# A hybrid decoder layer on eight cores: output units between the last key units, the norm's rows later, memory in quarters

## The diff under test

The 206 units and all their products stay. What moves or changes:

- **Order of units.** `out` 0 to 3 follow `k` 13, `out` 4 to 7 follow `k` 14, `out` 8 to 11 follow `v` C1 0, `out` 12 to 15 follow `mv` 0. `mk` and `mv` alternate around the `xq` units. `mk` units now hold four contraction tiles for all four heads, as `mv` units do.
- **Rows later.** SP issues the 4 MB of `rows` and the first bias tables after unit 10 (`v` B 0) and no longer before unit 6. The product that spreads the norm stands in `v` B 0 after its third quarter. The values of C0 are copied unscaled and scaled later by POOL. Head pair 0 moves from `v` B 0 to `v` B 1, pairs 1 to 3 one host on.
- **Memory in quarters** of 0.5 MB, two after `v` C1 0 and two after `v` C1 1, split by ACT and DVE in four heavy units.
- **Ring.** One slot less is kept (odd keys get a tile of their own), so the ring has slots 12 to 23; two of them hold rows until `v` B 1 is done.
- **Norm of C** is applied to the result of `out` 8 to 15 in the token layout, when it is added to `h`; the sum of `out` 0 to 7 is added before.
- **Start.** PE runs 20 products of constants first; `gains` come first on SP's queue; ACT loads the table of the root first.

```diff
-    plan += [("k", FIRST_C1 + i) for i in range(4)]
-    for i in range(4):
-        plan += [("v", V_C1, i), ("out", 2 * i), ("out", 2 * i + 1)]
-    plan += [("mk", n) for n in range(X_HEADS)] + [("mv", 0)]
-    plan += [("out", i) for i in range(8, KT)] + [("mv", 1)]
-    plan += [("xq", i) for i in range(4)] + [("mv", 2), ("mv", 3)] + [("xo", i) for i in range(X_HEADS)]
+    plan += [("k", FIRST_C1), ("k", FIRST_C1 + 1)] + [("out", i) for i in range(4)]
+    plan += [("k", FIRST_C1 + 2)] + [("out", i) for i in range(4, 8)] + [("k", FIRST_C1 + 3)]
+    plan += [("v", V_C1, 0)] + [("out", i) for i in range(8, 12)] + [("v", V_C1, i) for i in range(1, 4)]
+    plan += [("mk", 0), ("mv", 0)] + [("out", i) for i in range(12, KT)] + [("mk", 1)]
+    plan += [("xq", i) for i in range(4)] + [("mv", 1), ("mk", 2), ("mk", 3), ("mv", 2), ("mv", 3)]
+    plan += [("xo", i) for i in range(X_HEADS)]
...
-HOST = {AT["v", V_B, n]: n for n in range(FIRST_B)}
+HOST = {AT["v", V_B, n + 1]: n for n in range(FIRST_B - 1)}
+HOST[AT["k", FIRST_B]] = FIRST_B - 1
...
-A_HI, A_LO, VALUES_B, KEEP0, KEEP1, W_HI, RING0 = 0, 4, 8, 9, 10, 11, 13
+A_HI, A_LO, VALUES_B, KEEP, W_HI, RING0 = 0, 4, 8, 9, 10, 12
+MEM_SLOT = (0, 4, 1, 5)
...
                 if u == AT["v", V_A, 0]:
+                    for dst, src in ((ident, identity), (pair, pairs), (sink, sinks)):
+                        sp.dma_start(dst[:, :], src).then_inc(tables_landed, 16)
+                if u == AT["v", V_B, 0] + 1:
                     for b in range(KEY_BLOCKS):
                         sp.dma_start(row_at[b], rows[b]).then_inc(rows_landed[b], 16)
...
+                if step == ("v", V_B, 0):
+                    for b in range(KEY_BLOCKS):
+                        sum_rows(b)
+                    act.wait_ge(rows_summed, KEY_BLOCKS)
+                    root(N_KEY, rstd_col[:, :KEY_BLOCKS], rstd_col[:, :KEY_BLOCKS], D_MODEL)
+                    act.dma_start(row_at[KEY_BLOCKS], rows[KEY_BLOCKS]).then_inc(rows_landed[KEY_BLOCKS], 16)
+                    act.dma_start(tokens[:, KT * OWN:], x_own).then_inc(own_landed, 16)
                 if split_beside(v):
                     split_hi(split_beside(v))
...
-                if step == ("k", 0) and t == 3:
+                if step == ("v", V_B, 0) and t == 2:
                     pe.wait_ge(spread_ready, 1)
                     mm(ps[:, 6, :], ones[:, :], probs[:, :], start=True, stop=True).then_inc(spread_done, 1)
...
+            for _ in range(WARM_UP):
+                mm(ps[:, 7, :P], ones[:, :], ones[:, :], start=True, stop=True)
```

More of the change, by code:

```diff
@@ L152 @@
 RING = ring_slots()
-MEM_LOAD_AT = min(u for u in range(UNITS) if RING[u][1] > C1_DONE[1])
+MEM_SPLIT_AT = {AT["v", V_C1, 2]: 0, AT["v", V_C1, 3]: 1, AT["mk", 0]: 2, AT["mv", 0]: 3}
+MEM_LOAD_AT = {min(u for u in range(UNITS) if RING[u][1] > C1_DONE[i]): i for i in range(2)}
 def split_at(u):
@@ L221, in build @@
         rstd_h = small[:, 2:3]
+        rstd_c = small[:, 3:4]
         half_sums = small[:, 4:6]
@@ L349, in _ @@
         def _(sp):
+            sp.dma_start(gain[:, :], gains).then_inc(gain_landed, 16)
             for u in range(UNITS):
@@ L399, in _ @@
                                         lo_quarter[i][:, :, :OWN].bitcast(F32), ALU.add).then_inc(own_ready, 1)
+            pool.wait_ge(norm_ready, N_KEY)
+            pool.wait_ge(v_by_act, V_BY_ACT[V_C0])
+            pool.wait_ge(v_by_dve, V_BY_DVE[V_C0])
+            for b in range(len(V_BANKS[V_C0])):
+                last = nc.gpsimd.tensor_scalar(values_c0[:, b, :], values_c0[:, b, :], rstd_col[:, b:b + 1], None, ALU.mult)
+            last.then_inc(c0_scaled, 1)
+            pool.wait_ge(c0_scaled, 1)
             for n in range(ATTENTIONS):
@@ L484, in square_h @@
                     act.wait_ge(h_squared, 2 * stage + b + 1)
-            act.dma_start(gain[:, :], gains).then_inc(gain_landed, 16)
             act.wait_ge(consts_set, 1)
+            nc.scalar.activation(spare, eps, ACT.Sqrt)
             act.wait_ge(gain_landed, 16)
@@ L492, in _ @@
                 kind = step[0]
+                if step == ("v", V_B, 0):
[5 more added lines that the diff above has]
+                    act.dma_start(tokens[:, KT * OWN:], x_own).then_inc(own_landed, 16)
                 if split_beside(v):
                     split_hi(split_beside(v))
[L495 to L498, removed]
                 if step == ("v", V_A, 0):
[L500 to L506, removed]
                     copy_values(V_C0, AT["v", V_C0, 3])
-                if step == ("k", 0):
+                if step == ("v", V_B, 0):
                     copy_values(V_A, None)
@@ L999, in part @@
                 if kind == "mk":
-                    for k in range(4 * t, 4 * t + 4):
-                        pe.wait_ge(a_lo_done, KT + k + 1)
-                        last = product(ps[:, 6 + step[1] % 2, :MEM_LEN], hi[:, tile_of(k)], lo[:, tile_of(k)],
-                                       mem_hi[k], mem_lo[k], k == 0, k == KT - 1)
+                    k = 4 * step[1] + t
+                    pe.wait_ge(a_lo_done, KT + k + 1)
+                    for head in range(X_HEADS):
+                        at = slice(t * WIDE + head * P, t * WIDE + (head + 1) * P)
+                        last = product(ps[:, 6 + head // 2, head % 2 * MEM_LEN:(head % 2 + 1) * MEM_LEN], hi[:, at], lo[:, at],
+                                       mem_hi[k], mem_lo[k], k == 0 and head % 2 == 0, k == KT - 1 and head % 2 == 1)
                     return last
```

240 lines of the change are left out of this document (130 added, 110 removed).

## The computation

```python
a = rmsnorm(h, norm_mix)
h = h + hybrid_mixer(a, w_in, sinks, gain_a, gain_b, gain_c, w_out)
#   proj = a @ w_in -> qa, ka, va, qb, kb, vb, qc, kc, vc; attention A, B and C (16 pairs of heads)
#   y = concatenate([rmsnorm(oa, gain_a), rmsnorm(ob, gain_b), rmsnorm(oc, gain_c)]); return y @ w_out
mem_n = rmsnorm(mem, norm_mem)
h = h + memory_cross_attn(rmsnorm(h, norm_xattn), mem_n, wq, wk, wv, wo)
h = h + swiglu(rmsnorm(h, norm_ffn), w_gate, w_up, w_down)      # D_FF = 5632
return rmsnorm(h, norm_final)
```

## Baseline

| | us |
|---|---|
| median of 3 runs | 805.01 (803.72 to 805.6) |
| the profiled execution, its own time | 802.54 |
| span of its slowest core (core 6) | 800.8 |
| spans of the 8 cores | 796.3 to 800.8 |

### One profiled run, no edit

One profiled execution on the slowest core, in us unless ns is written; L12 is line 12 of the kernel. 1 busy time (PEld: TensorE's weight loads), 2 busy tenths in 40 slices (PEclk: granted clock), 3 DMA queues, 4 the chain that ended last, 5 costly groups with the idle time before them and its releaser, 6 DMA issues.

```text
span 800.8 us, 7898 instructions; the slowest of 8 cores (796.3 to 800.8 us)
## 1 busy us (share of the span) xinstructions
PE 653.4 (82%) x3414; PEld 383.5 (48%) x3414; DVE 157.8 (20%) x253; ACT 150.1 (19%) x207; POOL 14.6 (2%) x43
## 2 busy tenths in 40 slices
PE   4956999999999999999999986565756665766665
PEld 3736877777889986695753321111111111112311
DVE  3424223232335532551320000000000000000001
ACT  4328242221323331530312000000000000000001
POOL 0100000100000000000000000000000000000000
PEclk9986999999999999999999999999999999999999
DMA  8999994443664328999999999999999999999996
GB/s 232 295 340 341 339 317 166 164 178 115 223 234 172 126 106 282 330 342 345 349 319 346 345 352 322 345 347 348 343 331 343 345 350 320 347 345 348 340 327 233
DMA packets 38050, 234.00 MB, mean 292 GB/s; under 512 B 4480, under 2 KB 6272, under 8 KB 11136
## 3 DMA queue, kind: packets, MB, share of 16 engines
q1 hardware_dynamic: 35280, 227.43, 83.3%
q10 hardware_dynamic: 2736, 6.07, 2.3%
HBM read 232.96 MB, written 0.52 MB: 292 GB/s over the span
## 4 chain that ended last, share of the span: by engine, by line
PE 48%; DMA 44%; SPq 5%; ACT 2%; DVE 1%; issue 0%; ACTq 0%; DVEq 0%
DMA slot_raw<-stream 44%; PE ps L815 11%; PE ps L817 10%; PE ps L816 10%; PE ps L943 6%; PE ps L949 4%; PE ps L962 3%; SPq L380 2%; PE ps L834 1%; PE ps L821 1%; SPq L360 1%; PE ps L852 1%; ACT slot_raw L437 1%; SPq L362 0%; ACT slot L433 0%
## 5 line engine op out<-in xcount | busy, mean ns | idle before, releaser
L815 PE MATMUL ps<-slot 128*128 128x512 f32 (+2 forms) x480 | 182.7, 381 | 27.5 <-DVE slot L615 16.0
L962 PE MATMUL ps<-slot_raw,own 128*64 128x512 f32 x640 | 153.2, 612 | 57.8 <-DMA slot_raw<-stream 57.6
L816 PE MATMUL ps<-slot 128*128 128x512 f32 (+2 forms) x480 | 172.7, 360 | 0.0
L817 PE MATMUL ps<-slot 128*128 128x512 f32 (+2 forms) x480 | 172.6, 360 | 0.0
L943 PE MATMUL ps<-slot_raw,bias 128*64 128x512 f32 x352 | 86.5, 605 | 46.7 <-DMA slot_raw<-stream 46.7
L962 PEld LDWEIGHTS ps<-slot_raw,own 128*64 128x64 f32 x640 | 42.0, 138 | 166.6 <-DMA slot_raw<-stream 95.1
L815 PEld LDWEIGHTS ps<-slot 128*128 128x128 f32 x480 | 93.1, 194 | 50.1 <-issue 21.3
L816 PEld LDWEIGHTS ps<-slot 128*128 128x128 f32 x480 | 93.1, 194 | 11.2 <-issue 1.0
L817 PEld LDWEIGHTS ps<-slot 128*128 128x128 f32 x480 | 92.8, 193 | 10.7
L615 DVE TENSOR_TENSOR slot<-slot_raw,slot 128x2048 fp32r<-128x2048 f32 x30 | 68.6, 2287 | 46.1 <-ACT slot L433 46.1
L943 PEld LDWEIGHTS ps<-slot_raw,bias 128*64 128x64 f32 x352 | 22.5, 136 | 107.0 <-DMA slot_raw<-stream 70.9
(11 more groups left out here) (119 smaller groups left out, 258.1 us busy)
## 6 DMA issues: line engine op xcount, KB each, us to landing
slot_raw<-stream SPq DMA_DIRECT2D x200, 1024.0 KB, 32.1
slot_raw<-stream SPq DMA_DIRECT2D x24, 256.0 KB, 18.8
slot_raw<-rows SPq DMA_DIRECT2D x3, 1024.0 KB, 22.9
slot_raw<-x_keys SPq DMA_DIRECT2D x2, 1024.0 KB, 21.3
slot_raw<-rows ACTq DMA_DIRECT2D x2, 1024.0 KB, 13.9
slot_raw<-mem SPq DMA_DIRECT2D x2, 1024.0 KB, 10.8
bias<-bias_table ACTq DMA_DIRECT2D x8, 192.0 KB, 2.9
slot_raw<-x_keys SPq DMA_DIRECT2D x4, 256.0 KB, 7.1
```

Of the source, the lines that this page charges most:

```text
L815: mm(dst, l_hi, r_hi, start=start, stop=False)
L816: mm(dst, l_hi, r_lo, start=False, stop=False)
L817: return mm(dst, l_lo, r_hi, start=False, stop=stop)
L962: return mm(ps[half_of(t % 2), bank, :], own[:, k, :], ring(v)[:, quarter(t)], start=k == 0, stop=k == KT - 1)
```

## Timing with the edit

The edit saved 3.5% of the run time.

The changed kernel takes **776.92 us** (median of 9 runs, lowest 775.5); the kernel before took 805.11 us beside it. The ratio of the two is **0.965**, with a 95% interval of 0.9637 to 0.9663. The profiled execution had a time of its own of 776.36 us, for a span of 774.6.

What follows compares the result with a forecast made beforehand. PE was taken to bound 100 to 320 us and the weight stream the rest; 800.8 - 28.4 (8.5 head, 20 order) = 772.4 us of span, plus 1.7 is 774.1, set at 775.0 us; range 766 to 787.

Steps and rivals of the forecast that it cites:

- the two regimes: From 100 to 320 us PE is the bound, DMA share 0.54; from 320 us on the stream of weights is.
- Head: First stage, rows later: PE 8.5 us earlier at the end of `v` B 1, 105.4 for 113.9.
- Unit 11 lands where it did: Rows still stand ahead of unit 11 in SP's queue, so it lands at 78.5 us as before.
- ACT issues 1.5 MB at 76.9: ACT's loads share the rate by halves with SP's at once, so unit 12 lands at 86.3 us.
- the wait before `v` B 1 of 6.8 us: PE idles 6.8 us until unit 12 is split at 90.5; 3.0 us of low clock charged after it.
- The moment to follow is the end of `v` C1 3: It ends at 336.0 and frees unit 67's slot; unit 67 lands 4.8 us later, at 340.8: gain 28.4 us.
- Slack 1.4 us: Unit 70's slot is free at 343.8, needed by 345.2; PE waits in `mk` and `mv` beyond this lengthen the time.
- The other 20 are the order: Of the 28.4 us gain, 20 beyond the head's 8.5 come from the unit order, one more slot (3.1) included.
- From unit 67 on the same 139 loads follow: With transfers near full in both kernels, the end moves with unit 67's landing, 28.4 us earlier.
- Thin slack breaks: Rival, chance 0.11: a PE wait of 3 to 9 us around `mk` and `mv` dries the ring, 778 to 787 us.
- Signs given in advance: Profile signs, among them `v` B 1 starting at 88 to 92 us and unit 67 landing at 339 to 343.
- The slower stream: Rival, chance 0.04: the stream slows with eight cores loading without pause; 819 us at 3.4 us a load.

Runs made afterwards that it cites:

- Experiment 6: The changed kernel with 30 products of constants, 6.4 us of PE work, added in `k` 13; 20.0 us below the kernel before, a cost of 6.6 us.
- 3: The changed kernel with row loads back ahead of unit 6 and output units in their old places; 8.4 us below the kernel before, a cost of 18.2.
- 2: The changed kernel with only the output units put back in their old places; 17.3 us below the kernel before, a cost of 9.3 us.
- experiment 8: The changed kernel with first keys, A's query scaling, A's values and norm copy ahead of unit 12's split; 24.9 us below the kernel before, ratio 0.9841.
- 10: The edit of experiment 8 plus head pair 0's softmax ahead of unit 14's split on ACT; 31.2 us below the kernel before, ratio 0.9617.
- 5: The changed kernel with 30 products of constants, 6.4 us of PE work, added in `v` C1 3; 21.8 us below the kernel before, ratio 0.9938.
- 7: The changed kernel without the 20 products of constants at the start; 26.8 us below the kernel before, ratio 0.9639.

## Afterwards

### Why the prediction was right, and where it was not

The time is 776.9 us for 775.0, inside 766 to 787, and in the forecast's own range, 772 to 779. What carried it held: the two regimes, and the rule that idle transfer time filled ahead of the full stream comes off the end. Experiment 6 shows it at one to one for PE's work, 3 shows that the parts add, and 2 that the output units' places alone are worth 9.3 us with PE as full as before. But several terms missed and cancelled, and that 775.0 came within 2 us of the time is in part luck:

- **Head: 8.5 us predicted, 14.9 measured (13.6 over the cores).** Two steps failed. "Unit 11 lands where it did": it landed at 75.3, 3.2 us earlier (1.8 on the mean of the eight cores). And "ACT issues 1.5 MB at 76.9", with half the rate for each queue from then on: ACT's loads move nothing at first. Over the eight cores of both traces the first large packet of its queue, q10, starts 3.4 to 4.1 us after the issue. The queues of core 6 (packets, MB, share): before, from 76 to 78.5 us, then of the changed kernel from its issue to unit 12's landing (74.75 to 78.4), and from there to unit 14's (78.4 to 88.7):

```profile
q1 hardware_dynamic: 91, 0.65, 71.6%
q10 hardware_dynamic: 35, 0.29, 31.2%
```

```profile
q1 hardware_dynamic: 179, 1.31, 102.1%
```

```profile
q1 hardware_dynamic: 277, 2.01, 55.5%
q10 hardware_dynamic: 253, 1.50, 44.8%
```

So the 78.5 of before holds 0.29 MB of ACT's, 0.9 us. The other 2.3 us were there earlier: what had landed by 74.66 before, up to unit 10, had landed by 72.23 now; why is open. And unit 12, for which 86.3 was predicted, landed at 78.4, before ACT's queue had moved anything. ACT's 1.5 MB hit units 13 and 14 instead (unit 14 landed 10.3 us after unit 12, where two undisturbed loads take 6.2), and PE did not need those yet. So the wait before `v` B 1 of 6.8 us never came, nor the 3.0 us of low clock behind it: 105.4 - 6.8 - 3.0 = 95.6, and with the next item's 2.85 and 1.4 us it is 99.9, for 99.4 measured. The sharing itself was right. The Trainium skill (DMA: Bandwidth & Descriptors, Queues, rings and completion order) has each DMA engine take turns between the queue rows that have work; the 10.3 us agree with it.
- **A wait that no step named.** `q` unit 11 waits for the scaling of A's queries, which stands in order behind the split of unit 12 on DVE: 2.85 us, 5.1 on core 0. After it PE runs at the low level for a while (granted clock 0.50 from 84 to 86 us): 3.37 us for the 16 products that took 1.95 at full clock, so 1.4 us, where I had charged 3.0 for the low clock. Experiments 8 and 10 show that the wait can be turned into 4.7 us only if ACT's order is turned with it.
- **"The moment to follow is the end of `v` C1 3", and unit 67 "lands 4.8 us after" it.** It landed 9.0 us after. The stream was already full there in both kernels: the last pause ended near 315 us before and near 300 now, and the loads ahead of unit 67 were 4.2 us behind. Experiment 2 says the same: `v` C1 3 ended 9.7 us earlier, and unit 67 landed 12.1 later. PE was 5.7 us earlier than predicted (330.3 for 336.0), the landing only 1.5 (339.3 for 340.8), so the two misses cancel. Unit 67's landing measures the gain because it counts the bytes that are through, and not because the loads wait for `v` C1 3.
- **"Slack 1.4 us."** On core 6 it was 6.0 us at unit 70, for the same two reasons: PE was earlier, the loads behind. That 5 cost 4.8 us all the same shows that PE's time still counts there, by a sum that is not closed.
- **"The other 20 are the order."** Undone alone, the places are worth 9.3 us and the slot 2.4, 11.7 and not 20; the rows are worth 9.3, and 3.3 us are the rest, which I had put at nothing. The share of 20 came as a remainder of a landing time, and a remainder takes in the errors of all other terms.
- **"From unit 67 on the same 139 loads follow."** On core 6 the lead shrank from 29.9 to 26.2 us. One load of 0.5 MB, the final gains, stands behind unit 67 now and did not before; at the earlier trace rows's 339 GB/s that is 1.5 us. What the other 2.2 us are was not tried. Core 0 lost 2.4 us in all (30.4 to 28.0), of which the gains leave 0.9 open.
- **At nothing, rightly:** the products at the start (7) and POOL's scalings (4.79 us, hidden). *Thin slack breaks* did not come true.
- **Signs given in advance.** Right: the end of the gap, the wait in `v` B 0 (1.3 us), unit 67, the stream at 339 GB/s (334 from 460 us on), the DMA share above 0.54. Off: `v` B 1's start at 86.75 for 88 to 92 and its end at 99.4 for 103 to 107, the end of `v` C1 3 at 330 for 334 to 338, PE's first wait for the stream at 474 us for 440, and PE's idle time down by 24.7 us for some 28. The slower stream, whose rival stood at 0.04, did not show; the Trainium skill's figure (HBM Reference, Specifications (TRN2)) of about 358 GB/s for each core of a pair is not reached in any slice of the two pages, 352 GB/s before and 349 now being the highest.

### What to carry to other kernels

Where a full ring makes one engine's progress open the loads, ask first where the transfers pause, and how many bytes are through when the pauses end; PE's microseconds count in full up to there. Light units that free slots belong ahead of it, between the last heavy ones. Added work behind it is not free either: 6.4 us of it cost 4.8 here. A landing time read from a trace depends on what was issued beside it and on when that began to move: before it is carried over, count the bytes of each queue ahead of it. And each part of such a gain should be worked out by itself, since what is left over as a remainder is only as good as the rest.

### What the runs showed of the hardware

- Two queues' loads do not meet at once: beside SP's full stream the first large packet of ACT's loads started 3.4 to 4.1 us after the issue (16 cores of two traces). So 1.5 MB issued by ACT 0.6 us before unit 11 landed cost units 11 and 12 nothing that shows, and units 13 and 14 together about 4 us (10.3 for 6.2).
- An engine that waits in order for a landing holds all that is behind it: 7.63 us of ACT's wait cost PE 3.3 us in experiment 8, from an edit that only moved work earlier.
- A short pause can cost clock too. Before unit 11 in the changed kernel, cores 1, 2, 5 and 7 waited 1.6 to 2.5 us and took 1.95 us for its 16 products; cores 0, 3, 4 and 6 waited 2.7 to 5.1 us, the granted clock fell to 0.50, and they took 2.8 to 3.7 us. On core 6 `v` B 1's second product came at the full level again.
- The chips differ: in the executions that count in the ratios, the kernel before took 804 to 807 us on one and 812 to 817 on another, the changed one 776 to 780 and 786 to 788. The ratio is 0.965 on the first and 0.9689 (0.9645 to 0.9734) on the other.
